# One pass for the first tile of a decoder layer: projection, attention, gMLP and the samples' scores together, and weights in half chunks for the other tiles

## The chip, the cores and the metric

The kernel runs on one core of one Trainium2 chip. The metric is the device time of one execution, in microseconds (us). The median of three runs of the kernel before is 3998.2 us (3997.87 to 4001.17).

## What is computed

One layer of a decoder, in f32, for a prompt of 512 rows and for 8 samples of one row each with a cache of earlier rows. Cut from the reference:

```
sh1, sc1, gt1, sh2, sc2, gt2 = ada_mod(c, w_ada, b_ada)      # silu(c) @ w_ada + b_ada
h = rms_norm(x, norm_g[0]) * (1 + sc1) + sh1
proj = h @ w_in                                             # 2048 x 5632
q, k, v, gu, gv = jnp.split(proj, ...)                      # 3 x 1536, 2 x 512
att = ...  # 3 groups of 8 heads, dilations 1, 4, 16, 129 keys a row; softmax over groups
           # samples: the same, with keys and values from the caches
gvn = layer_norm(gelu(gv)); gm = gelu(gu) * (tril(w_s) @ gvn + b_s)   # chunks of 128 rows
x = x + gt1 * rms_norm(concat(att, gm) @ w_out, norm_g[1])
h = rms_norm(x, norm_g[2]) * (1 + sc2) + sh2
x = x + gt2 * rms_norm(peer(h, w_q, sub_keys, expert_u, expert_v), norm_g[3])   # 128 gathered experts a row
```

Other outputs are the rows of k and v, and the normalised gv of the samples.

## The kernel before, in words

The prompt is four tiles of 128 rows. Tile 0 goes first, together with the 8 samples (`FIRST`, 136 columns), so that gathers of its experts can run beside the stages of tiles 1 to 3. `program` (L2353) calls the stages one after the other; a stage allocates its buffers and semaphores and gives each engine a list of its own, and a following stage starts after the one before has ended. In order, with their stretches in the profiled run: `modulation_stage` (0 to 106.9 us), `projection_stage` "proj1" (L429; to 355.5), `mixer_stage` "mix1" (L579; to 476.4), `output_stage` and `routing_stage` for tile 0 (to 740.5), `front_stage` "front2" (L1095; projection, attention and gMLP of tiles 1 to 3 in one pass, to about 1447), output and routing for those, and `expert_stage`.

All loads of weights are issued by SP, on one hardware queue that serves them in the order of issue. w_in comes in 22 chunks of 256 columns (`CK`), 2048 KB each, into two buffers. TensorE (PE) makes of one chunk two steps of 128 columns: 16 products in which the weights are stationary and the 136 rows move, so that a step gives transposed columns. Between the steps it also multiplies the modulation's weights: the class `Modulation` (L124) cuts w_ada into chunks of four parts, 2048 KB each; `load` (L160) issues a part, `multiply` (L167) makes its 16 products, `fold` (L181) adds bias and gain on DVE. In the projection there are 16 parts, one after each of the first 16 chunks. The buffers of the parts are freed by one semaphore for each position in a chunk (`part_used[q]`).

`TurnedProduct` (L373) carries a step on: ScalarE copies the transposed columns from PSUM (`copy`), PE turns them back, one step later (`turn_back`, L400), and DVE copies the turned rows to `out` (`place`, L418, the copy itself L420). For the columns of k, ScalarE makes a second copy, `kperm`, with the rows in the order of tiles 1 to 3. SP stores each chunk of `out` in DRAM (`proj_d`), prompt and samples, and at the end the four pieces of kperm (`kT_d`). Chunks come in the order of the columns: q, k, v, gu, gv.

`mixer_stage` then reads from `proj_d` what it needs: for the prompt's tile q, k, v and the gMLP input, turned once more by PE; for the samples each row of q, broadcast to 128 partitions (`qb`, 768 KB), and the cached keys (`k_s`, three pieces of 256 KB a sample) and values (`v_s`, issued by GpSimd). For each of the 8 heads there is a chain: PE makes the scores, DVE adds the mask and takes the maximum (L847 and the lines ahead of it), ScalarE makes the exponentials, PE turns the probabilities, ScalarE copies them, PE mixes the values, DVE normalises. In the same loop DVE makes the product of one sample's keys with its q (`product_of`, L780) and sums it (`sums_of`). The gMLP's Gelu, and its Sqrt (L908), run ahead of the heads. GpSimd builds the masks and masks w_s (L724). The stage ends with the samples' softmax and mixing: the scores are turned (L1034), a sample's own key is scored apart and brought over through DRAM (`self_d`), eight groups of products with the cached values follow, and the result is stored in `mix_d`.

`front_stage` already has the form of one pass for tiles 1 to 3 (W = 384 columns): its steps follow the class `Blocks` (first half of the heads: q, k, v; second half; then gMLP), weights in two buffers, `block_done` freeing one (SP, L1217 to L1225), and PE waiting for a chunk ahead of its first step (L1600 to L1605). GpSimd issues gathers of experts beside it.

## Time and profile before

| | |
|---|---|
| runs | 3998.2 us median, 3997.87 to 4001.17 |
| profiled execution, its own time | 3998.13 us |
| its span, first to last instruction | 3996.4 us |
| mean granted clock of TensorE | 0.919 of full speed |
| busy: PE, DVE, GpSimd, ScalarE | 3067.9, 2125.6, 1258.2, 870.9 us |
| moved by DMA | 1468.95 MB, mean 368 GB/s |

How to read it: a busy time is the sum of an engine's instructions over the whole span, in which stages with different limits follow each other, so the shares of one stretch say more than those of the whole. The granted clock is 1 at 2.4 GHz and 0.5 at 1.2 GHz. The DMA share is the mean busy share of the core's 16 DMA engines in a stretch.

### The profile page before, as it was taken

How to read it: one execution, taken by the hardware profiler on the slowest of the kernel's cores; microseconds unless marked ns; L12 is line 12 of the kernel's file. 1: busy time of each engine (PE TensorE's matmuls, PEld its weight loads, DVE VectorE, ACT ScalarE, POOL GpSimd, SP SyncE). 2: the span in 40 equal slices, each digit the busy share in tenths (PEclk: the TensorE clock that was granted, in tenths of full speed). 3: DMA queues.
4: the chain of work that ended last, by engine and by line, in shares of the span. 5: the costliest groups of instructions: out<-in, count | busy, mean ns of one | idle time of the engine just before them, and what ended most of it. 6: DMA issues, size and time to landing. Idle time of an engine off the chain costs nothing.

```text
span 3996.4 us, 34700 instructions
## 1 busy us (share of the span) xinstructions
PE 3067.9 (77%) x11650; PEld 1682.4 (42%) x11650; DVE 2125.6 (53%) x3294; ACT 870.9 (22%) x2175; POOL 1258.2 (31%) x1130
## 2 busy tenths in 40 slices
PE   4795576578999979689777777777777787777775
PEld 2674465445565568555332222233323232222221
DVE  1112512377776645655555555566666665555543
ACT  1001101212254431211222222222222222222212
POOL 0001000133344214234444433333444343433432
PEclk8897598789999979889899999999999999999998
DMA  9997598699999779789899999999999999999997
GB/s 377 367 346 244 174 323 297 219 373 372 331 340 362 249 278 396 278 329 382 343 421 422 422 422 422 422 422 422 422 422 422 422 421 422 422 422 422 422 422 311
DMA packets 406670, 1468.95 MB, mean 368 GB/s; under 512 B 43449, under 2 KB 231201, under 8 KB 266009
## 3 DMA queue, kind: packets, MB, share of 16 engines
q0 software_dynamic: 152848, 1098.41, 66.9%
q1 hardware_dynamic: 228802, 355.55, 25.3%
q10 hardware_dynamic: 24896, 13.39, 1.1%
q8 instruction: 71, 1.16, 0.1%
q14 instruction: 53, 0.43, 0.0%
HBM read 1432.21 MB, written 39.86 MB: 368 GB/s over the span
## 4 chain that ended last, share of the span: by engine, by line
issue 24%; POOL 14%; DMA 13%; DVE 1%; ACT 0%; POOLq 0%; PE 0%; SPq 0%; DVEq 0%; ACTq 0%; PEldq 0%
DMA slots_u<-in_expert_u_dram,experts 11%; POOL slots_u L2146 6%; POOL exp_v_more L2147 4%; POOL slots_v L2147 3%; DMA slots_u<-in_expert_u_dram,exp_experts_s 1%; DVE slots_u L547 0%; DMA exp_gain_s<-mods_d 0%; DVE exp_y L2168 0%; POOLq L2142 0%; DVE exp_y L2169 0%; PE exp_acc L2344 0%; ACT exp_acc L2246 0%; ACT exp_y L2245 0%; ACT L2248 0%; DVE exp_onehot L1889 0%
## 5 line engine op out<-in xcount | busy, mean ns | idle before, releaser
L2296 PE MATMUL exp_acc<-slots_v,exp_diag 128*128 128x512 f32 x1600 | 758.2, 620 | 258.2 <-ACT exp_diag L2236 246.1
L2296 PE MATMUL exp_acc<-exp_v_more,exp_diag 128*128 128x512 f32 x1568 | 751.6, 630 | 214.5 <-ACT exp_diag L2236 214.1
L547 DVE CUSTOM_DVE_ANT_0 slots_u<-slots_u,exp_h_odd 128x2048 f32<-128x2048 f32 x256 | 586.7, 2292 | 538.4 <-DMA slots_u<-in_expert_u_dram,experts 535.9
L2146 POOL DMA_INDIRECT slots_u<-in_expert_u_dram,experts x392 | 383.3, 978 | 1056.6 <-DVE slots_dots L547 967.1
L547 DVE CUSTOM_DVE_ANT_0 slots_u<-slots_u,slots_h 128x2048 f32<-128x2048 f32 x256 | 584.5, 2289 | 243.8 <-DMA slots_u<-in_expert_u_dram,experts 210.1
L2296 PEld LDWEIGHTS exp_acc<-slots_v,exp_diag 128*128 128x128 f32 x1600 | 297.5, 195 | 719.1 <-ACT exp_diag L2236 403.1
L2296 PEld LDWEIGHTS exp_acc<-exp_v_more,exp_diag 128*128 128x128 f32 x1568 | 300.3, 199 | 664.6 <-issue 458.6
L1605 PE MATMUL front_low<-front_hT,front_w 128*128 128x384 f32 x1408 | 492.5, 500 | 45.8 <-DMA front_w<-in_w_in_dram 45.1
L553 ACT ACTIVATE slots_gelu<-slots_dots 128x1 f32<-128x1 f32 x520 | 105.5, 203 | 1607.3 <-DVE slots_dots L547 1597.4
L534 POOL DMA_INDIRECT slots_u<-in_expert_u_dram,experts x120 | 228.4, 1903 | 681.5 <-DVE slots_sum L567 633.7
L567 DVE SCALAR_TENSOR_TENSOR slots_sum<-slots_v,slots_weight,slots_sum 128x2048 f32<-128x2048 f32 x116 | 272.0, 2345 | 186.8 <-ACT slots_weight L560 185.8
L1605 PEld LDWEIGHTS front_low<-front_hT,front_w 128*128 128x128 f32 x1408 | 264.1, 194 | 214.6 <-DMA front_w<-in_w_in_dram 48.8
L2147 POOL DMA_INDIRECT slots_v<-in_expert_v_dram,experts x196 | 237.9, 1214 | 60.2 <-issue 60.2
L2028 PE MATMUL route_acc<-hT,route_w 128*128 128x136 f32 (+1 forms) x1024 | 232.9, 389 | 24.7 <-DMA route_w<-in_w_q_dram 24.6
L2147 POOL DMA_INDIRECT exp_v_more<-in_expert_v_dram,experts x196 | 187.4, 956 | 61.9 <-issue 61.9
L391 PE MATMUL proj_product_acc<-hT,w 128*128 128x136 f32 x1408 | 178.0, 286 | 31.7 <-DMA w<-in_w_in_dram 24.4
L2028 PEld LDWEIGHTS route_acc<-hT,route_w 128*128 128x128 f32 x1024 | 159.7, 194 | 100.0 <-DMA route_w<-in_w_q_dram 32.7
L391 PEld LDWEIGHTS proj_product_acc<-hT,w 128*128 128x128 f32 x1408 | 171.8, 196 | 40.8 <-DMA w<-in_w_in_dram 32.0
L1822 PE MATMUL out_acc<-out_w,hT 128*128 128x256 f32 x768 | 177.3, 396 | 12.4 <-DMA out_w<-in_w_out_dram 12.4
L1822 PEld LDWEIGHTS out_acc<-out_w,hT 128*128 128x128 f32 x768 | 153.1, 200 | 36.4 <-DMA out_w<-in_w_out_dram 9.5
L535 POOL DMA_INDIRECT slots_v<-in_expert_v_dram,experts x120 | 156.5, 1304 | 36.6 <-issue 36.6
L2236 ACT ACTIVATE exp_diag<-ident,slots_weight 128x128 f32<-128x128 f32 x396 | 158.9, 401 | 12.9
(372 smaller groups left out, 2382.1 us busy)
## 6 DMA issues: line engine op xcount, KB each, us to landing
w<-in_w_in_dram SPq DMA_DIRECT2D x22, 2048.0 KB, 14.2
front_w<-in_w_in_dram SPq DMA_DIRECT2D x22, 2048.0 KB, 23.9
ada_ada_w<-in_w_ada_dram SPq DMA_DIRECT2D x16, 2048.0 KB, 23.9
proj_ada_w<-in_w_ada_dram SPq DMA_DIRECT2D x16, 2048.0 KB, 17.3
out_w<-in_w_out_dram SPq DMA_DIRECT2D x16, 2048.0 KB, 18.6
route_w<-in_w_q_dram SPq DMA_DIRECT2D x16, 2048.0 KB, 20.8
out_ada_w<-in_w_ada_dram SPq DMA_DIRECT2D x8, 2048.0 KB
route_ada_w<-in_w_ada_dram SPq DMA_DIRECT2D x8, 2048.0 KB, 19.6
```

The source lines that it names most:

```text
L391: last = self.nc.tensor.matmul(self.acc[b][:, 0:self.W], self.w[:, j, k, b * P:(b + 1) * P], self.hT[:, k, :], start=(k == 0), stop=(k == ...
L534: pool.indirect_dma_start(self.u[:, j], None, self.U, at).then_inc(self.u_in[j], 16)
L535: pool.indirect_dma_start(self.v[:, j], None, self.V, at).then_inc(self.v_in[j], 16)
L547: self.nc.vector.tensor_tensor_reduce(u, u, h2, 1.0, 0.0, ALU.mult, ALU.add, self.dots[:, e:e + 1])\
L567: self.nc.vector.scalar_tensor_tensor(self.sum[:], self.v[:, j], self.weight[:, j:j + 1], self.sum[:], ALU.mult, ALU.add).then_inc(self.v_ ...
L1605: last = nc.tensor.matmul(acc[s % 2][:, 0:W], w[:, c % 2, k, s % 2 * P:(s % 2 + 1) * P], hT[:, k], start=(k == 0), stop=(k == KD - 1))
L1822: last = nc.tensor.matmul(acc[t][0:n, 0:CK], hT[:, k, c:c + n], w[:, j, k, :], start=(k == 0), stop=(k == KD - 1))
L2028: last = nc.tensor.matmul(acc[b][:, 0:W], w[:, j, k, b * P:(b + 1) * P], hT[:, k, :], start=(k == 0), stop=(k == KD - 1))
L2146: pool.indirect_dma_start(slots.u[:, j], None, slots.U, at).then_inc(slots.u_in[j], 16)
L2147: pool.indirect_dma_start(v_of(k % VR), None, slots.V, at).then_inc(v_in[k % VR], 16)
L2236: nc.scalar.activation(diag[:, e], ident[:], ACT.Copy, scale=slots.weight[:, j:j + 1])\
L2296: last = nc.tensor.matmul(acc[:, c * N:(c + 1) * N], lhsT, rows[:, c * N:(c + 1) * N], **flags)
```

## The change

`projection_stage` and `mixer_stage` give way to one `first_stage`. It walks the 44 steps in the order of `Blocks`: 18 steps (9 chunks) of q, k and v for the heads 0 to 3 of each group, 18 for the heads 4 to 7, then eight of gMLP: g, g, u, u, g, g, u, u. q and k stay on the chip as transposed columns (`qT`, `kT`), v as turned rows. The 8 heads' pieces (scores, turning of probabilities, mixing) stand inside the steps 20 to 23 and 37 to 42 (`UNIT_STEPS`), between a step's 16 products. For q only the samples' columns are turned back. Stored in `proj_d` are k and v of the prompt's tile and all of the samples' q, k and v. The samples' products with the cached keys stand in DVE's steps 29 to 36. A chunk's store is issued by SP three chunks later, behind that chunk's weights and part; the loads of cached keys and q rows, the stores of kperm, the samples' own scores and the 24 loads of cached values (now on SP) stand at fixed chunks. The modulation's 16 parts are spread over the first 36 steps, in a ring of two buffers. Gelu, Exp and Sqrt of ScalarE now mix in the steps 37 to 44. GpSimd issues 20 small loads, clears buffers and makes the masks; its last instruction masks w_s, and PE waits for that ahead of everything else in the stage.

In `front_stage` a chunk of weights comes in two halves of 1024 KB, eight of the sixteen products' rows each: the first half's buffer is free when the eighth product of the chunk's second step is done (`half_used`), and PE waits for the second half at the ninth product of the chunk's first step.

`Modulation` takes a ring of single parts, with one semaphore for their use: eight in the modulation stage, two in the new stage, four in the output and routing stages of tile 0 (the same number of bytes as before there). `modulation_stage` loads the first two chunks of w_in by `Blocks`. The classes `Blocks` and `Slots` only move. The core of the diff:

```diff
...
+        self.w = m.sb("ada_w", [P, ring, self.KP, self.WIDE])
...
+        n = i * self.PARTS + q
+        after(eng, self.part_used, n - self.ring + 1)
         c, k = self.first + i, slice(q * self.KP, (q + 1) * self.KP)
-        eng.dma_start(self.w[:, i % self.buffers, k], self.w_view[:, k, c * self.WIDE:(c + 1) * self.WIDE])\
-           .then_inc(self.w_in[i % self.buffers][q], 16)
+        eng.dma_start(self.w[:, n % self.ring], self.w_view[:, k, c * self.WIDE:(c + 1) * self.WIDE])\
+           .then_inc(self.w_in[n % self.ring], 16)
...
-        last.then_inc(self.part_used[q], 1)
-        if q == self.PARTS - 1:
-            pe.wait_ge(self.part_used[q], i + 1)
-            pe.sem_inc(self.chunk_done, 1)
...
+        last.then_inc(self.part_used, 1)
...
-        dve.wait_ge(self.chunk_done, i + 1)
+        dve.wait_ge(self.part_used, self.PARTS * (i + 1))
...
+        ada = Modulation(m, nc, condT, w_ada, b_ada, norm_g, mods_d, 0, ADA_FIRST, 8, [low[:, 0], low[:, 1]])
...
+                col = Blocks().column(2 * j)
+                sp.dma_start(w[:, j], w_in[0].rearrange("(k p) n -> p k n", p=P)[:, :, col:col + CK])\
...
+    RING = 2
+    LAST_PART = 2 * HALF
+    UNIT_STEPS = (20, 21, 22, 23, 37, 38, 39, 40, 41, 42)
+    at_step = {s: pos for pos, s in enumerate(UNIT_STEPS)}
+    PRODUCTS = 29
...
+        ada = Modulation(m, nc, *ada_inputs, mods_d, ADA_FIRST, ADA_SECOND, RING, [])
+        PARTS = ada.count * ada.PARTS
+        parts_at = lambda s: range(PARTS * min(s, LAST_PART) // LAST_PART, PARTS * min(s + 1, LAST_PART) // LAST_PART)
+        qT, kT = m.sb("qT", [P, PLANES, W]), m.sb("kT", [P, PLANES, W])
...
+        ada_room = ada.w[:].rearrange("p s k n -> p (s k n)")
+        v_of = [ada_room[:, b * ATT:(b + 1) * ATT] for b in range(5)] + [k_s[:, 0], k_s[:, 1], qb[:, 0]]
...
+            def load_key(b):
+                if b >= 2:
+                    sp.wait_ge(S["q_used"], b - 1)
                 for g in range(GROUPS):
+                    sp.dma_start(k_s[:, b % 2, g * GW:(g + 1) * GW], cached(g, b, 0)).then_inc(sk_in[b % 2], 16)
...
+            next_part = RING
+            for c in range(2, STEPS // 2 + 3):
+                sp.wait_ge(S["block_done"], min(2 * c - 2, STEPS))
+                if c < STEPS // 2:
+                    sp.dma_start(w[:, c % 2], w_view[:, :, B.column(2 * c):B.column(2 * c) + CK])\
+                      .then_inc(w_ready[c % 2], 16)
+                while next_part < PARTS and next_part - RING < parts_at(min(2 * c - 3, STEPS)).stop:
+                    ada.load(sp, next_part // ada.PARTS, next_part % ada.PARTS)
+                    next_part += 1
+                store(c - 3) if c - 3 >= 0 and c - 3 < STEPS // 2 else None
+                if c == 4:
+                    load_key(0)
+                    load_key(1)
+                if c == 15:
+                    samples_stored(12)
+                    load_q(0)
+                    load_q(1)
+                if 16 <= c < 19:
+                    for b in (2 * c - 30, 2 * c - 29):
+                        load_key(b)
+                        load_q(b)
+                if c == 18:
+                    samples_stored(15)
+                    sp.dma_start(own[:].rearrange("b a c -> b (a c)"), proj_d[SEQ:TOK, 0:V0]).then_inc(S["own_in"], 16)
+                    sp.wait_ge(S["kperm_set"], PLANES)
+                    for r in range(NT):
+                        sp.dma_start(kT_d.rearrange("a c r i -> c a r i")[:, :, r, 0:P // NT], kperm[:, :, r])\
+                          .then_inc(S["kperm_stored"], 16)
+                if c == 20:
                     sp.wait_ge(S["self_set"], 1)
                     sp.dma_start(self_d[0], oself[:].rearrange("b h g -> b (h g)")).then_inc(S["self_stored"], 16)
                     sp.wait_ge(S["self_stored"], 16)
                     with nc.allow_non_contiguous_dma(reason="one score of each row and group"):
                         sp.dma_start(srow[:, :, P:P + 1], self_d[0].rearrange("b (h g o) -> (b h) g o", g=GROUPS, o=1))\
                           .then_inc(S["self_in"], 16)
+                if c == 21:
+                    sp.wait_ge(ada.part_used, PARTS)
+                    for b in range(5):
+                        load_value(b)
+                    sp.wait_ge(S["q_used"], NS)
+                    for b in range(5, NS):
+                        load_value(b)
+                    samples_stored(18)
...
+            pool.dma_start(wn[:], w_s[0].rearrange("h q p -> q h p")).then_inc(S["g_const"], 16)
...
+            ada.load_vectors(pool)
+            with nc.allow_non_contiguous_dma(reason="four weights of one position"):
+                for h in range(GM_HEADS):
+                    pool.dma_start(w00[:, h, :], bcast(w_s[0, h, 0:1, 0:1], NS)).then_inc(S["s_const"], 16)
+                    pool.dma_start(b00[:, h, :], bcast(b_s[0, h:h + 1, 0:1], NS)).then_inc(S["s_const"], 16)
...
+            for tile in (gv, gu, gst, pT, sample_of_row):
+                nc.gpsimd.memset(tile[:], 0.0).then_inc(S["zeroed"], 1)
+            nc.gpsimd.memset(eps[:], EPS).then_inc(S["zeroed"], 1)
+            chain = Chain(pool, S["masks"])
+            chain.link(nc.gpsimd.memset(mask[:], 0.0))
...
+            pool.wait_ge(S["g_const"], 16 * 4)
             nc.gpsimd.affine_select(out=wn[:], in_=wn[:], compare_op=ALU.is_ge, fill=0.0, base=0,
+                                    pattern=[[0, GM_HEADS], [-1, P]], channel_multiplier=1).then_inc(S["w_masked"], 1)
...
+                if kind == "q":
+                    nc.scalar.copy(qT[:, B.plane(b)], acc[b % 2][:, 0:W]).then_inc(S["copied"], 1)
+                    return
+                if kind == "k":
+                    nc.scalar.copy(kperm[:, B.plane(b)], acc[b % 2][:, 0:P].rearrange("p (i r) -> p r i", r=NT))\
+                        .then_inc(S["kperm_set"], 1)
+                    nc.scalar.copy(kT[:, B.plane(b)], acc[b % 2][:, 0:W]).then_inc(S["copied"], 1)
+                    return
+                after(act, S["turned"], b)
+                nc.scalar.activation(colT[:], acc[b % 2][:, 0:W], ACT.Gelu_apprx_tanh if kind in "gu" else ACT.Copy)\
+                    .then_inc(S["copied"], 1)
...
+            for s in range(STEPS + 3):
+                if 0 < s <= STEPS:
+                    take(s - 1)
+                if s in at_step:
+                    position(at_step[s])
+                if 2 <= s < STEPS + 2 and B.kind(s - 2) == "g":
+                    root(head_of(s - 2))
+                if 3 <= s < STEPS + 3 and B.kind(s - 3) == "u":
+                    store_gm(head_of(s - 3))
+                if s == STEPS:
+                    ada.store(act)
...
+            def place(b):
+                kind, a = B.kind(b), b // 2
+                dve.wait_ge(S["turned"], b + 1)
+                half = slice(b % 2 * P, (b % 2 + 1) * P)
+                if kind in "qkv":
+                    after(dve, stored_s[a % 2], 16 * (a // 2))
+                    if kind == "k":
+                        after(dve, stored_k[a % 2], 16 * chunks_before(a, "k", a % 2))
+                        nc.vector.tensor_copy(kn[:, a % 2, half], psB[:, 0:P])
+                    if kind == "v":
+                        col = B.column(b) - V0
+                        nc.vector.tensor_copy(v[:, col:col + P], psB[:, 0:P])
+                    nc.vector.tensor_copy(sn[:, a % 2, half], psB[0:NS, P:2 * P]).then_inc(S["placed"], 1)
...
+            for s in range(STEPS + 3):
+                if 0 < s <= STEPS:
+                    place(s - 1)
+                if s in at_step:
+                    position(at_step[s])
+                if PRODUCTS <= s < PRODUCTS + NS:
+                    product_of(s - PRODUCTS)
+                if PRODUCTS < s <= PRODUCTS + NS:
+                    sums_of(s - PRODUCTS - 1)
+                if s == PRODUCTS + NS:
+                    own_keys()
+                if 2 <= s < STEPS + 2 and B.kind(s - 2) == "u":
+                    gated(head_of(s - 2))
+                if 3 <= s < STEPS + 3 and B.kind(s - 3) == "g":
+                    normalise(head_of(s - 3))
+                if 2 <= s < STEPS + 2 and B.kind(s - 2) == "g":
+                    centre(head_of(s - 2))
+                for n in parts_at(s - 1) if s else ():
+                    if n % ada.PARTS == ada.PARTS - 1:
+                        ada.fold(dve, n // ada.PARTS)
...
+            pe.wait_ge(S["w_masked"], 1)
...
+            def turn_back(b):
+                kind = B.kind(b)
+                src = {"q": qT[:, B.plane(b)], "k": kT[:, B.plane(b)]}.get(kind, colT[:])
+                pe.wait_ge(S["copied"], b + 1)
+                after(pe, S["placed"], b)
+                if kind != "q":
+                    nc.tensor.transpose(psB[:, 0:P], src[:, 0:P], ident[:])
+                nc.tensor.transpose(psB[0:NS, P:2 * P], src[:, P:W], ident[:]).then_inc(S["turned"], 1)
...
+            for s in range(STEPS):
+                c, pos = s // 2, at_step.get(s)
+                if s % 2 == 0:
+                    pe.wait_ge(w_ready[c % 2], 16 * (c // 2) + 16)
+                after(pe, S["copied"], s - 1)
+                for k in range(KD):
+                    last = nc.tensor.matmul(acc[s % 2][:, 0:W], w[:, c % 2, k, s % 2 * P:(s % 2 + 1) * P], hT[:, k],
+                                            start=(k == 0), stop=(k == KD - 1))
+                    if pos is not None:
+                        if k == 2 and pos < HEADS:
+                            score(pos)
+                        if k == 6 and 0 <= pos - 1 < HEADS:
+                            turn_probs(pos - 1)
+                        if k == 12 and 0 <= pos - 2:
+                            mix(pos - 2)
+                    if k == 1 and s >= 4 and B.kind(s - 4) == "g":
+                        spatial(head_of(s - 4))
+                    if k == 9 and s:
+                        turn_back(s - 1)
+                last.then_inc(S["block_done"], 1)
+                for n in parts_at(s):
+                    ada.multiply(pe, n // ada.PARTS, n % ada.PARTS)
+            turn_back(STEPS - 1)
...
+            def load_half(c, a):
+                k = slice(a * KD // 2, (a + 1) * KD // 2)
+                sp.dma_start(w[:, c % 2, k], w_view[:, k, B.column(2 * c):B.column(2 * c) + CK])\
+                  .then_inc(w_ready[c % 2][a], 16)
+            load_half(0, 0)
+            load_half(0, 1)
...
             for c in range(1, STEPS // 2):
                 if c >= 2:
+                    sp.wait_ge(S["half_used"], c - 1)
+                load_half(c, 0)
+                if c >= 2:
                     sp.wait_ge(S["block_done"], 2 * c - 2)
-                sp.dma_start(w[:, c % 2], w_view[:, :, B.column(2 * c):B.column(2 * c) + CK])\
-                  .then_inc(w_ready[c % 2], 16)
+                load_half(c, 1)
...
                 if s % 2 == 0:
-                    pe.wait_ge(w_ready[c % 2], 16 * (c // 2) + 16)
+                    pe.wait_ge(w_ready[c % 2][0], 16 * (c // 2) + 16)
                 after(pe, S["copied"], s - 1)
                 for k in range(KD):
+                    if s % 2 == 0 and k == KD // 2:
+                        pe.wait_ge(w_ready[c % 2][1], 16 * (c // 2) + 16)
                     last = nc.tensor.matmul(acc[s % 2][:, 0:W], w[:, c % 2, k, s % 2 * P:(s % 2 + 1) * P], hT[:, k],
                                             start=(k == 0), stop=(k == KD - 1))
+                    if s % 2 and k == KD // 2 - 1:
+                        last.then_inc(S["half_used"], 1)
...
+        ada = Modulation(m, nc, *ada_inputs, mods_d, ADA_FIRST + ADA_SECOND, ADA_THIRD, 4, [m.ps("ada_acc", [P, 512])])\
...
+        ada = Modulation(m, nc, *ada_inputs, mods_d, Modulation.CHUNKS - ADA_FOURTH, ADA_FOURTH, 4, [m.ps("ada_acc", [P, 512])])\
...
-            projection_stage(nc, "proj1", FIRST, ident, hT, w, w_ready, mods_d, w_in, proj_d, kT_d, ada_inputs)
-        mixer_stage(nc, "mix1", FIRST, 1, ident, proj_d, cache, gm_ln_g, gm_ln_b, w_s, b_s, mix_d, self_d, outs)
+            first_stage(nc, "first", ident, hT, w, w_ready, mods_d, w_in, proj_d, kT_d, cache, gm_ln_g, gm_ln_b, w_s, b_s,
+                        mix_d, self_d, outs, ada_inputs)
...
```

## Rows read from the trace of the kernel before

**Rows 1.** windows: stretch, length, busy us (instructions) by engine, PEclk, DMA, GB/s
```profile
106.90:355.50 248.60, 213.37 (x2008) 190.09 (x2008) 30.95 (x112) 13.98 (x56) 4.40 (x8) 0.95 0.93 322
...
355.50:476.40 120.90, 52.42 (x223) 35.98 (x223) 67.94 (x108) 22.47 (x43) 16.60 (x36) 0.54 0.56 199
...
425.00:450.00 25.00, 15.69 (x67) 14.20 (x67) 24.65 (x37) 5.83 (x16) 0.00 (x0) 0.50 0.68 242
...
825.00:852.00 27.00, 0.22 (x2) 0.05 (x1) 23.64 (x36) 4.73 (x11) 11.27 (x8) 0.57 1.02 413
...
1446.70:3996.40 2549.70, 1952.94 (x4772) 897.06 (x4772) 1486.61 (x2244) 556.01 (x1547) 980.54 (x902) 0.95 0.97 399
```

**Rows 2.** timeline of PE in the projection: start, length, instructions, idle before
```profile
106.92 10.12 PE L391 MATMUL proj_product_acc<-hT,w 128*128 128x136 f32 x64 [6.58 <-PEq L58]
...
195.57 3.97 PE L391 MATMUL proj_product_acc<-hT,w 128*128 128x136 f32 x32 [1.14 <-DMA w<-in_w_in_dram]
...
203.62 1.91 PE L173 MATMUL proj_ada_acc<-proj_ada_w,condT 128*9 128x256 f32 x32
...
206.73 3.97 PE L391 MATMUL proj_product_acc<-hT,w 128*128 128x136 f32 x32 [1.20 <-DMA w<-in_w_in_dram]
...
303.03 3.87 PE L391 MATMUL proj_product_acc<-hT,w 128*128 128x136 f32 x32
...
310.98 3.97 PE L391 MATMUL proj_product_acc<-hT,w 128*128 128x136 f32 x32
```

**Rows 3.** timeline at the mixer's end, all engines
```profile
436.69 1.75 DVE L780 TENSOR_TENSOR mix_prod<-mix_k_s,mix_qb 128x1536 f32<-128x1536 f32 x1
...
446.62 1.75 DVE L780 TENSOR_TENSOR mix_prod<-mix_k_s,mix_qb 128x1536 f32<-128x1536 f32 x1
...
453.21 0.82 PE L1034 MATMUL mix_psP<-ident,mix_s 128*64 128x128 f32 x3 [2.46 <-DVE mix_s L784]
...
476.39 0.72 SPq L1666 DMA_DIRECT2D out_xin<-mix_d  x2
```

**Rows 4.** DMA issues, projection and mixer: count, KB each, us to landing
```profile
mix_k_s<-in_cache_kv_dil_dram SPq DMA_DIRECT2D x24, 256.0 KB, 5.9
...
mix_qb<-proj_d SPq DMA_DIRECT2D x8, 768.0 KB, 6.4
...
mix_srow<-self_d SPq DMA_DIRECT2D x1, 0.8 KB, 2.4
```

**Rows 5.** timeline of POOL, start of the projection and in the mixer
```profile
107.40 0.57 POOL L153 DMA_DIRECT2D proj_ada_bias<-in_b_ada_dram  x1 [100.82 <-POOLq L58]
...
373.43 0.63 POOL L724 TENSOR_SCALAR_AFFINE_SELECT mix_wn<-mix_wn 128x512 f32<-128x512 f32 x1 [4.63 <-DMA mix_b<-in_b_s_dram]
...
374.80 0.74 POOL L730 MEMSET mix_pT<- 128x768 f32 x1
```

**Rows 6.** groups by line and shape, projection and mixer: busy, mean ns | idle
```profile
L780 DVE TENSOR_TENSOR mix_prod<-mix_k_s,mix_qb 128x1536 f32<-128x1536 f32 x8 | 14.0, 1748 | 0.0
...
L847 DVE TENSOR_REDUCE mix_top<-mix_scores 128x1 f32<-128x384 f32 x8 | 4.4, 553 | 0.3
...
L420 DVE COPY proj_out<-proj_product_back 128x128 f32<-128x128 f32 x44 | 12.8, 292 | 210.1 <-PE proj_product_back L403 209.9
...
L908 ACT ACT_TABLE_LOAD x2 | 2.6, 1283 | 0.2 <-POOL mix_near L732 0.2
```

**Rows 7.** waits of PE in tiles 1 to 3: total us, times, longest
```profile
PE front_low L1605 <- DMA front_w<-in_w_in_dram: 45.1, 6, 26.8
```

**Rows 8.** timeline of SP and PE in tiles 1 to 3
```profile
804.57 22.67 SPq L1222 DMA_DIRECT2D front_w<-in_w_in_dram  x2
...
851.95 40.35 PE L1605 MATMUL front_low<-front_hT,front_w 128*128 128x384 f32 x118 [26.78 <-DMA front_w<-in_w_in_dram]
...
904.39 10.49 PE L1605 MATMUL front_low<-front_hT,front_w 128*128 128x384 f32 x32
...
915.15 10.49 PE L1605 MATMUL front_low<-front_hT,front_w 128*128 128x384 f32 x32
```

884 lines of the change are left out of this document (363 added, 521 removed).

## The prediction, made before the change was run

> **What bounds the kernel now.** I read the stretches first [rows 1]. The profiled run took 3998.1 us by its own clock (span 3996.4 and 1.7 around it), level with the median 3998.2 of the runs shown, so the sum below is made against 3998.1. The last stretch, 2550 us that are mostly the experts, runs at a DMA share of 0.97; no edit is in it, so it only moves to an earlier or later place. The two stretches that the change fuses take 248.6 us (projection, PE 86% busy, DMA 0.93) and 120.9 us (mixer, PE 43%, DMA 0.56, clock 0.54): the mixer is a chain of waits with idle engines, and it holds nothing that fills them.
>
> Then the order of PE's work in the projection [rows 2]. While the modulation parts run, a chunk starts every 11.16 us (195.57 to 206.73) and each waits 1.1 to 1.2 us for its weights: two 2048 KB loads and 136 KB of stores pass in that time, 379 KB per us, so one load is worth 5.4 us. Without parts a chunk takes PE 7.95 us (303.03 to 310.98), a part 1.91. The stretch is thus bound by DMA first and by PE later, close to balance in both.
>
> The mixer's end [rows 3] is a serial tail: from the turning of the samples' scores (453.21) to the next stage's first load (476.39) 23.2 us.
>
> **The change, part by part.**
>
> *Start.* PE now enters the stage with its first product at 106.92. In the new stage PE first waits for the masked w_s, and the instruction that masks it is the last of GpSimd's list: 4 + 8 + 8 DMA issues at 0.57 (11.4), six memsets (about 3.0: 0.74 for 768 elements, two have 1024), five small mask operations (2.1, an estimate from these two rows' sizes) and the masking itself (0.63) [rows 5], begun at 107.4: 124.5, with the turning of w_s 125.6. Everything of PE is queued behind it, and SP with it, since the third chunk's load waits for PE's first: +18.7 us. Only two modulation parts load meanwhile. The bounds are +16 and +22.
>
> *Chunks 0 to 15.* Removed is nothing of PE's 7.95. The 16 parts spread over 18 chunks instead of 16: PE 7.95 + 0.89 x 1.91 = 9.7 a chunk; DMA 5.4 + 0.93 x 5.4 + 0.2 of smaller stores = 10.6, so DMA again sets the pace once its initial lead is used up. Chunk 0 takes 10.1 (cold, as now), chunks 1 to 3 take 9.7 each: 164.8. Twelve chunks at 10.6: 292. The first two keys (1536 KB) are hidden in the lead; the first two q rows (1536 KB) are not: +4. A head now passes every 4.97 us (two between 436.69 and 446.62 [rows 3]), and PE is busy 15.7 of 25 us at clock 0.50 [rows 1]: 3.1 us a head, 1.6 at the full clock. Steps 20 to 23 get four such pieces, partly beside DMA: +3. Chunk 16 starts at 299.
>
> *Chunks 16 to 18.* SP loads two keys and two q rows in each, 3072 KB by [rows 4] = 8.1 us, in the same queue as the weights: 18.7 a chunk. DVE's product of a sample (1.75) and its sums (as many elements) [rows 6] wait for them, and DVE's copies, which PE's turning back needs, are queued behind; SP's next key waits for the product, and the next weights are behind it. These waits are the same bytes seen from other engines, so I count them once. At 18 no part is left, but the four stores of kperm in 128-byte runs come ahead of chunk 19's weights: below 2 (their 768 KB), above 6.4 (what a transfer of as many KB takes to land [rows 4]), I take 4. 299 + 18.7 + 18.7 + 17.5 = 354. For q and k the bounds are 8.1 and 8.9 (the mixer moves 199 GB/s at a share of 0.56, so 347 KB per us at 1).
>
> *Steps 38 to 43.* The six heads of the second half, the gMLP and the samples' own scores fall together. PE alone would need 3.97 + 1.6 = 5.6 a step. But PE's turning back waits for ScalarE's copy of the step before; ScalarE is held by the Sqrt, which waits for DVE's variance; DVE comes to that only after its copies (2 x 0.29), the head's mask and maximum (0.55 each) and five gMLP operations. Added to a Gelu table load of 1.28 [rows 6] this loop is about 8 us in gMLP steps and 5.5 in others. I take 6.6: 40 for six steps, 6 for the last gMLP head, 2 for the wait on the stored attention half. Between the ends 5.6 and 11.0 (low clock) it stands nearer the lower, as [rows 2] keep the clock up through waits of 1 us. PE is done at 402.
>
> *Tail.* 23.2 as now, less 1.5 for a warmer clock: 424. The values (6144 KB, 16 us) start at step 40 and land about 388, before they are needed at about 405. Removed with the old mixer are its reads of q, k, v, gMLP input and their turning; all of it was beside or inside the 120.9 us. The stage ends at 424 instead of 476.4: **-52**.
>
> *Half chunks for tiles 1 to 3.* PE waits 45.1 us for weights there in six waits, 26.8 in the longest [rows 7]: chunk 2, issued at 804.57, is there at 851.95 [rows 8], while the gathers fill the DMA (1.02 from 825 on [rows 1]). A PE step is 10.76 us (904.39 to 915.15). With halves the first load goes out 5.4 us earlier, and the second half is needed 5.4 us later: up to 10.7 of the 26.8, and all of the other 18.3 if the queue has room. A full queue hands PE's gain to the gathers' loss, so of the 18.3 I take a quarter: 10.7 + 4.6 = **-15**, bounds 0 and -29. An extra issue of 0.4 us on SP is hidden: its queue waits for PE.
>
> *Rings of four or eight parts* in the other stages hold the same bytes in the same order: 0.
>
> Sum: 3998.1 - 52 - 15 = **3931**.
>
> What speaks against the change is ScalarE: in steps 37 to 44 it goes from Gelu to Exp to Sqrt and back, some 15 table loads. The row has 1283 ns each, with 0.2 us idle ahead of two [rows 6]; six of them lie on the loop above, the rest in ScalarE's waits. The Trainium skill (ScalarE: Activation LUTs, What ACT_TABLE_LOAD costs, and Table sets: the hidden batching unit) says to batch by table set and puts a switch at 2.66 us, 1.38 of it a drain. By that the 15 would cost 40 us instead of 19 and the sum would be about 3951. The row's idle time shows no such drain.
>
> **The rivals.**
> - *All table loads on the path.* If none hides, nine more add 11.5 us: 3943. For it: ScalarE's copy gates PE. Against: ScalarE's share in the projection is 6% [rows 1], so it mostly waits. The page named above would have this and more. Chance 0.09.
> - *The queue never idles.* From the third chunk's load (135.6) on some 91,000 KB remain: 240 us, 376; with the last products and the tail 400, and -20 in tiles 1 to 3: 3902. Against: the loops of steps 38 to 43. 0.17.
> - *A loop through the samples' stores.* DVE's copy of chunk a waits until chunk a-2's store has landed, which SP now issues one chunk later, behind a weight chunk and a part: 10.8 and some 2.4 [rows 4] to land, then 7.8 of PE until SP goes on: 21 for two chunks, just in time. With one load more in the queue it is 26.4: 2.6 a chunk more, over 12 chunks +31: 3962. 0.21.
> - *Slower: TensorE stays at its low clock.* The mixer has 0.54 with PE 43% busy [rows 1]. If the new waits hold 1.2 GHz in the fused stage, a chunk takes 2 x 9.7 = 19.4 for 10.6: 12 x 8.8 + 2 + 6 x (11.0 - 6.6) = +134: 4065. Half of it, for half the stage, gives back the 67. It decides from there on. Against: [rows 2], which run on at 3.97 a step after waits of 1.2. 0.05.
> - *The change gives back what it takes:* the store loop, the low clock in the last six steps and nothing in tiles 1 to 3: 3931 + 31 + 18 + 15 = 3995. 0.05.
>
> **How the numbers follow.** My forecast has 0.43 and is the likeliest single case. 0.2%, 8 us, is about what a measurement of this kernel can tell from no change. Faster by more: 0.43 + 0.09 + 0.17 + 0.21 = 0.90; the same 0.05; slower 0.05. The range leaves out the last two cases and the outer part of the store loop and of the idle-free queue: 3896 to 3972; the bounds of steps 38 to 43 (-6, +26) and of tiles 1 to 3 (-14, +15) are inside.
>
> **What would show it.** Right: PE's first product of the stage at 124 to 127, released by GpSimd; chunk starts 10 to 11 us apart up to step 32, then about 19; steps 38 to 43 at 6 to 7; the output stage's first load at 415 to 435; waits for weights in tiles 1 to 3 of 25 to 35 us in all, the longest about 16. Wrong: chunk starts of 13 us with DVE waiting for a store; a granted clock near 0.5 in the chunks; table loads with idle time of over 1 us; or a later stage that grows by what the first one loses.

## The result and the profile after

The changed kernel takes 3976.96 us (median of four runs, 3974.72 to 3981.69) against 3999.68 for the kernel before (four runs, 3997.87 to 4006.04): 0.9931 of it, with a 95% interval of 0.9916 to 0.9946. It is faster by 23 us, where 67 were forecast, and the time lies outside the stated range.

The stages show where. The first is counted from 106.9 us, the end of the modulation; each of the others begins with SP's first load. The lengths come from the timelines of SP in the two profiled executions (span before 3996.4, after 3974.2 us; the changed kernel's own time was 3976.05).

| stage | before | after | difference | forecast |
|---|---|---|---|---|
| projection and mixer, or first_stage | 369.5 | 336.8 | -32.7 | -52 |
| output, tile 0 | 146.8 | 145.0 | -1.8 | 0 |
| routing, tile 0 | 117.3 | 117.3 | 0 | 0 |
| tiles 1 to 3, front_stage | 711.3 | 700.7 | -10.6 | -15 |
| output, tiles 1 to 3 | 256.0 | 276.0 | +20.0 | 0 |
| routing, tiles 1 to 3 | 204.5 | 208.6 | +4.1 | 0 |
| experts | 2084.1 | 2082.8 | -1.3 | 0 |

Half of the miss lies in stages that the prediction put at nothing. First the fused stage, in windows of the changed kernel with the columns of [rows 1], and PE's waits in it (total, times, longest):

```profile
106.90:125.00 18.10, 0.00 (x0) 0.00 (x0) 0.83 (x3) 0.00 (x0) 15.75 (x32) 0.50 0.90 272
125.00:150.00 25.00, 24.95 (x229) 22.54 (x233) 3.00 (x12) 2.01 (x7) 0.00 (x0) 0.93 0.46 149
150.00:175.00 25.00, 21.70 (x186) 18.24 (x182) 1.51 (x6) 1.48 (x7) 0.00 (x0) 0.86 1.06 380
250.00:275.00 25.00, 23.45 (x226) 20.27 (x226) 4.37 (x13) 4.79 (x16) 0.00 (x0) 1.00 0.81 281
...
333.00:352.00 19.00, 13.64 (x100) 11.49 (x100) 7.70 (x8) 0.57 (x2) 0.00 (x0) 0.82 1.05 386
...
421.00:443.70 22.70, 13.07 (x67) 3.31 (x65) 9.79 (x17) 1.99 (x3) 0.01 (x1) 0.80 0.04 7
```

```profile
PE first_ps L907 <- POOL first_wn L674: 23.5, 1, 23.5
PE first_ps L945 <- DVE first_sn L782: 22.1, 12, 3.9
PE first_ps L960 <- DMA w<-in_w_in_dram: 11.8, 5, 8.5
PE first_ps L945 <- ACT first_colT L697: 6.5, 3, 4.5
PE first_ps L946 <- DVE first_sn L782: 5.0, 2, 3.3
```

PE stands idle to 125, as forecast; then, between 125 and 150, the queue of loads is at a share of 0.46. It is full from 150 to about 235 and falls again to 0.81 in the steps 20 to 23. PE's timeline gives the marks (start, length, instructions, idle before):

```profile
125.05 1.12 PE L907 MATMUL first_ps<-ident,first_wn 128*128 128x128 f32 x4 [23.54 <-POOL first_wn L674]
...
160.20 0.37 PE L946 MATMUL first_ps<-ident,first_qT 128*8 128x128 f32 x1 [3.30 <-DVE first_sn L782]
160.36 2.93 PE L960 MATMUL first_ps<-hT,w 128*128 128x136 f32 x12
163.22 3.36 PE L175 MATMUL first_ps<-first_ada_w,condT 128*9 128x256 f32 x32
...
186.81 0.45 PE L945 MATMUL first_ps<-ident,first_kT 128*128 128x128 f32 x1 [3.41 <-DVE first_sn L782]
...
314.23 2.58 PE L960 MATMUL first_ps<-hT,w 128*128 128x136 f32 x20
...
333.18 4.25 PE L960 MATMUL first_ps<-hT,w 128*128 128x136 f32 x20 [2.17 <-DMA w<-in_w_in_dram]
...
352.49 2.58 PE L960 MATMUL first_ps<-hT,w 128*128 128x136 f32 x20 [0.56 <-DMA w<-in_w_in_dram]
...
371.70 1.73 PE L960 MATMUL first_ps<-hT,w 128*128 128x136 f32 x6 [8.53 <-DMA w<-in_w_in_dram]
```

First product at 125.05 (forecast 125.6), chunk 16 at 314.2 (299), the chunks 16 to 18 take 19.0, 19.3 and 19.2 (18.7, 18.7, 17.5). The rows at 160.36 and 163.22 show PE behind a wait of 3.3 us: twelve matmul instructions (two for each product of a step) take 2.93 us where others take 1.55, a part 3.36 where it takes 1.91 [rows 2]; the granted clock of that window is 0.86. The steps 38 to 43 run from 371.70 to 412.2, 40.5 us where 39.6 were forecast, and the tail from there on ends at 443.69, 22.8 after the turning of the scores (21.7).

In tiles 1 to 3 the waits for weights of [rows 7] fell from 45.1 to 21.7 us. Part of that came back as a wait for the folds that are loaded from `proj_d`, which was 0.7 us in the kernel before:

```profile
PE front_low L1609 <- DMA front_w<-in_w_in_dram: 21.7, 3, 15.8
PE front_low L1544 <- DMA front_arena<-proj_d: 9.5, 1, 9.5
```

And the output stage of tiles 1 to 3, PE's chunks of weights in the kernel before and then in the changed kernel, same columns (one chunk is x96; the chunks are numbered from 0):

```profile
1471.68 44.45 PE L1822 MATMUL out_acc<-out_w,hT 128*128 128x256 f32 x192 [4.13 <-DMA out_w<-in_w_out_dram]
1518.97 44.72 PE L1822 MATMUL out_acc<-out_w,hT 128*128 128x256 f32 x192 [2.84 <-DMA out_w<-in_w_out_dram]
1566.80 44.70 PE L1822 MATMUL out_acc<-out_w,hT 128*128 128x256 f32 x192 [3.11 <-DMA out_w<-in_w_out_dram]
1613.80 43.39 PE L1822 MATMUL out_acc<-out_w,hT 128*128 128x256 f32 x192 [2.31 <-DMA out_w<-in_w_out_dram]
```

```profile
1427.59 44.13 PE L1828 MATMUL out_acc<-out_w,hT 128*128 128x256 f32 x192 [3.19 <-DMA out_w<-in_w_out_dram]
1473.17 20.99 PE L1828 MATMUL out_acc<-out_w,hT 128*128 128x256 f32 x96 [1.46 <-DMA out_w<-in_w_out_dram]
1508.14 63.85 PE L1828 MATMUL out_acc<-out_w,hT 128*128 128x256 f32 x288 [13.98 <-DMA out_w<-in_w_out_dram]
1587.66 44.32 PE L1828 MATMUL out_acc<-out_w,hT 128*128 128x256 f32 x192 [15.67 <-DMA out_w<-in_w_out_dram]
```

Eight chunks of 22 us each. Before, the waits are 2 to 4 us; after, chunk 3 comes 14.0 us late and chunk 6 15.7. What happens at the first of them is seen on three engines, ScalarE, GpSimd and (as windows) the DMA share in the last column but one:

```profile
1494.70 0.29 ACT L1062 ACTIVATE slots_weight<-slots_gelu,gates 128x1 f32<-128x1 f32 x1
1516.77 0.37 ACT L1736 COPY out_y<-out_acc 128x256 f32<-128x256 f32 x1 [21.77 <-PE out_acc L1828]
```

```profile
1500.79 0.94 POOL L1037 DMA_INDIRECT slots_v<-in_expert_v_dram,experts  x1 [0.30 <-issue]
1520.73 0.94 POOL L1036 DMA_INDIRECT slots_u<-in_expert_u_dram,experts  x1 [19.00 <-DVE slots_sum L1069]
```

```profile
1471.70:1508.10 36.40, 21.00 (x97) 18.17 (x96) 18.25 (x12) 3.07 (x12) 13.06 (x9) 0.85 1.03 406
1514.00:1520.00 6.00, 6.00 (x29) 5.31 (x28) 2.35 (x1) 0.77 (x3) 0.00 (x0) 1.00 0.43 170
```

ScalarE's list has a gate of the experts' sums and a copy of PE's result in turn, so while PE waits for weights ScalarE waits for PE (21.77 us), DVE's sum waits for ScalarE, and GpSimd issues no gather for 19 us. The queues run dry (0.43 from 1514 to 1520) just when PE goes on. Chunk 3 itself was issued at 1471.74, behind two loads of residual rows, and took 36.4 us under a share of 1.03:

```profile
1451.44 6.93 SPq L1678 DMA_DIRECT2D out_xin<-in_x_prompt_dram  x2
1471.74 22.82 SPq L1685 DMA_DIRECT2D out_w<-in_w_out_dram  x2
```

The gathers' queue (q0) had most of the DMA engines' time. Its share and that of SP's queue (q1) between 1472 and 1508, and then in the kernel before between 1516 and 1541, where chunk 3 took 24.6 us and GpSimd paused for 10.8 us between two gathers (packets, MB, share):

```profile
q0 software_dynamic: 1501, 10.89, 73.8%
q1 hardware_dynamic: 2721, 3.72, 29.0%
...
q0 software_dynamic: 924, 6.70, 65.0%
q1 hardware_dynamic: 2281, 3.39, 38.2%
```

### The profile page after: what moved, and what is told of

It reads as the page before. It is cut to its first block, busy times and chain, and to the rows that moved or that the text cites. A ratio compares the mean times of both kernels' runs of the same rounds, so it can differ in the third digit from the quotient of the medians.

```text
span 3974.2 us, 34607 instructions
## 1 busy us (share of the span) xinstructions
PE 3056.8 (77%) x11614; PEld 1675.8 (42%) x11614; DVE 2123.0 (53%) x3289; ACT 884.4 (22%) x2189; POOL 1252.7 (32%) x1119
## 4 chain that ended last, share of the span: by engine, by line
issue 25%; POOL 14%; DMA 13%; DVE 1%; ACT 0%; POOLq 0%; PE 0%; SPq 0%; DVEq 0%; ACTq 0%; PEldq 0%
DMA slots_u<-in_expert_u_dram,experts 11%; POOL slots_u L2152 6%; POOL exp_v_more L2153 4%; POOL slots_v L2153 3%; DMA slots_u<-in_expert_u_dram,exp_experts_s 1%; DVE slots_u L1049 0%; DMA exp_gain_s<-mods_d 0%; DVE exp_y L2174 0%; POOLq L2148 0%; DVE exp_y L2175 0%; PE exp_acc L2350 0%; ACT exp_acc L2252 0%; ACT exp_y L2251 0%; ACT L2254 0%; DVE exp_onehot L1895 0%
## 5 line engine op out<-in xcount | busy, mean ns | idle before, releaser
L1609 PE MATMUL front_low<-front_hT,front_w 128*128 128x384 f32 x1408 | 490.1, 499 | 22.4 <-DMA front_w<-in_w_in_dram 21.7
L960 PE MATMUL first_ps<-hT,w 128*128 128x136 f32 x1408 | 192.6, 293 | 11.8 <-DMA w<-in_w_in_dram 11.8
L960 PEld LDWEIGHTS first_ps<-hT,w 128*128 128x128 f32 x1408 | 181.0, 201 | 21.7 <-DMA w<-in_w_in_dram 13.8
## 6 DMA issues: line engine op xcount, KB each, us to landing
route_ada_w<-in_w_ada_dram SPq DMA_DIRECT2D x8, 2048.0 KB, 19.3
```

Source lines behind the costliest of these rows:

```text
L960: last = nc.tensor.matmul(acc[s % 2][:, 0:W], w[:, c % 2, k, s % 2 * P:(s % 2 + 1) * P], hT[:, k], start=(k == 0), stop=(k == KD - 1))
L1609: last = nc.tensor.matmul(acc[s % 2][:, 0:W], w[:, c % 2, k, s % 2 * P:(s % 2 + 1) * P], hT[:, k], start=(k == 0), stop=(k == KD - 1))
```

## The experiments

Stage lengths below are read as in the table above. Profiles of the same first stage differ by up to 2 us from run to run (336.7, 336.8, 338.1 and 338.5; mean 337.5, with which the changed ones are compared). The runs e5 to e10 are single executions with one profile each, so a difference of 3 us there is not far above that spread.

**e1: more buffers for the stores.** The prediction's rival of a loop through the samples' stores, which PE's waits seem to bear out: 27.1 us for DVE's copies. In some 20 of them the copy had itself waited for a store; in the other 6.7 it stood behind the samples' products.

```diff
-        kn, sn = m.sb("kn", [P, 2, CK]), m.sb("sn", [NS, 2, CK])
+        NB = 4
+        kn, sn = m.sb("kn", [P, NB, CK]), m.sb("sn", [NS, NB, CK])
...
```

> The changed kernel with four buffers in place of two for the rows that DVE writes and SP stores (kn, sn). Theory: in chunks 0 to 15 PE's turning back waits 27.1 us for DVE, which waits for the store of two chunks earlier; with four buffers these waits vanish, the step-32 product starts at about 300 us instead of 314.2, the output stage's first load comes at 428 to 431 instead of 443.7. Rival: the stretch is held by DMA bytes and the wait for stores only shows it; then PE waits as long for weights instead, and the stage still ends at 441 to 444.

The first stage took 337.6 us: no gain. PE's waits in it:

```profile
PE first_ps L962 <- DMA w<-in_w_in_dram: 22.0, 9, 8.5
PE first_ps L947 <- DVE first_sn L784: 16.9, 4, 6.8
...
PE first_ps L175 <- DMA first_ada_w<-in_w_ada_dram: 3.3, 3, 1.4
```

The waits for stores ahead of step 30 are gone (four are left, behind the samples' products), and waits for weights and parts stand in their place, 22.0 and 3.3 us. Chunk 16 starts at 313.1 instead of 314.2. The theory falls: without the waits for stores PE waits for the queue of loads, and the stage is as long.

**e2 and e3: each half of the change alone.** e2 puts the new `front_stage` into the kernel before, e3 the old one into the changed kernel.

> The kernel before with the half chunks of tiles 1 to 3 alone. Theory: the fused pass of tiles 1 to 3 takes 700 to 703 us instead of 711.3 (the halves alone bring the 10.6 of the changed kernel), PE waits about 22 us for weights there instead of 45.1. Of the output stage behind it, two theories: if the half chunks leave the gathers in a worse state, it takes about 276 us instead of 256 and the whole gains nothing or loses (3998 to 4010); if its length hangs on how loads and gathers happen to meet, it may be anything between 250 and 280.

> The changed kernel with whole chunks again in tiles 1 to 3. Theory: the first stage still ends 32 to 33 us earlier than before, tiles 1 to 3 take 711 us as before. The output stage of tiles 1 to 3: 256 us if the half chunks are what lengthens it (total about 3966), between 250 and 280 if it is how loads and gathers meet.

e2: tiles 1 to 3 700.9 us, the output stage behind them 266.8, the whole 0.9971 (0.9959 to 0.9983) of before. e3: first stage 338.5, tiles 1 to 3 714.4, output stage 276.9, the whole 0.9938 (0.9921 to 0.9956). The half chunks are not what lengthens the output stage; it is longer without them too. Their 10 us hold in the mean: over all profiles tiles 1 to 3 take 703.9 to 714.4 us with whole chunks (five, mean 709.8) and 694.1 to 701.4 with halves (ten, mean 699.4), so a single pair of profiles can miss the gain by some us.

**e4: later loads of what is not weights** in the output stage of tiles 1 to 3.

```diff
-                if c == 2:
+                if c == 2 and product:
                     load_x()
-                if c == 4:
+                if c == 4 and product:
                     load_mods(sp, mods_d, GT1, vec[GT1], mod_in[GT1])
-                if c == 5 and not ada:
-                    load_mods(sp, mods_d, SC2, vec[SC2], mod_in[SC2])
+            if not product:
+                load_mods(sp, mods_d, GT1, vec[GT1], mod_in[GT1])
+                load_x()
+                load_mods(sp, mods_d, SC2, vec[SC2], mod_in[SC2])
```

> The changed kernel; in the output stage of tiles 1 to 3 the loads of the residual rows, of the gate and of the scale (4 MB) are issued behind the last chunk of weights instead of ahead of chunks 3, 5 and 6. Theory: those loads, beside gathers, make chunks 3 and 6 late (PE waits 14.0 and 15.7 us), and through ScalarE's list PE's waits stop the gathers; with them gone PE waits under 15 us for weights in all and the stage takes 245 to 258 us instead of 276, the total 3950 to 3960. Rival: the gathers alone starve the weights; then PE still waits over 25 us and the stage takes 270 to 285.

(`product` exists in the stage of tile 0 alone, which keeps the old order.) 252.4 us instead of 276.0, and the whole 0.9851 (0.9819 to 0.9882). PE's waits for weights are 11.1 us in all:

```profile
1427.23 44.33 PE L1830 MATMUL out_acc<-out_w,hT 128*128 128x256 f32 x192 [3.56 <-DMA out_w<-in_w_out_dram]
1473.61 41.71 PE L1830 MATMUL out_acc<-out_w,hT 128*128 128x256 f32 x192 [2.05 <-DMA out_w<-in_w_out_dram]
1518.79 44.63 PE L1830 MATMUL out_acc<-out_w,hT 128*128 128x256 f32 x192 [3.48 <-DMA out_w<-in_w_out_dram]
1565.44 43.39 PE L1830 MATMUL out_acc<-out_w,hT 128*128 128x256 f32 x192 [2.01 <-DMA out_w<-in_w_out_dram]
```

**e5: the same edit on the kernel before.**

> The kernel before with the late loads of e4_extras_late alone. Theory: the output stage of tiles 1 to 3 is then freed of what makes its weights late, whatever lies ahead of it, so it takes 248 to 256 us here too, against 256.0 in the kernel before, where loads and gathers happened to meet well: the total gains 0 to 8 us. Rival: the late loads bring the same 24 us on every kernel; then the stage takes about 232.

248.5 us. With those loads out of the way the stage takes the same on either kernel within 4 us. The kernel before gains 7.5 us by it against its first profile, and 15.5 against that of e11 below, so a part of the 24 us of e4 only makes good what the changed kernel had lost there.

**e6: a pause of 2.4 us.** ScalarE copies four times 128x512 ahead of the loop.

```diff
+                act.wait_ge(psT_free, 4 * NTL)
+                for i in range(4):
+                    after(act, pause, i)
+                    nc.scalar.copy(y[0:P, 0, 0:512].rearrange("p (a b) -> p a b", a=4), hT[:, 0:4, 0:P]).then_inc(pause, 1)
+                act.wait_ge(pause, 4)
```

> The kernel before with four extra copies (about 0.6 us each) on ScalarE ahead of its first product's copy in the output stage of tiles 1 to 3, so that the gathers begin 2.4 us later against the weights. Theory (how loads and gathers meet decides): the stage's 256 us change by much more than the 2.4 us put in, to 262 to 280, with one or two waits for weights of over 8 us. Rival (the length of this stage follows from the stages ahead, as their half chunks or the state of the gathers): it takes 256 to 259.

260.1 us, between the two theories. Chunk 3 was late by 13.3 us, which it was not in the profile of the kernel before, and chunk 6 was in time. That the pause made chunk 3 late is not shown: in e11, next, it is as late without one.

**e11 and e12: both kernels again**, unchanged, on the chip of e9 and e10.

> The kernel before, unchanged, once more. If the 256.0 us of its output stage of tiles 1 to 3 belong to one way of meeting of loads and gathers, this profile may show another, 260 to 270 us with a late chunk of weights and a stop of the gathers, and a total above 4005; if they belong to the kernel, it shows 255 to 257 again.

> The changed kernel, unchanged, once more, beside the kernel before on the same chip. The stages up to tiles 1 to 3 end as before, within 3 us (first stage at 441 to 446, tiles 1 to 3 698 to 702 us). If the late chunks 3 and 6 belong to this kernel's way of meeting, its output stage of tiles 1 to 3 takes 273 to 279 us again.

The kernel before now took 264.0 us for the stage, with chunk 3 late, and 4002.8 in all (ten runs from 4002.0 to 4015.7 us). The changed kernel took 275.5, with first stage 338.1 and tiles 1 to 3 701.2; its nine runs lie between 3945.8 and 3989.5, and the ratio on this chip is 0.9905 (0.9877 to 0.9933). PE's row of chunk 3 in the new profile of the kernel before, to be read against the four shown above:

```profile
1549.14 43.14 PE L1822 MATMUL out_acc<-out_w,hT 128*128 128x256 f32 x192 [16.87 <-DMA out_w<-in_w_out_dram]
```

It waits 16.87 us, where none waited over 4.13. So the good meeting of [rows 1]'s execution is not a property of the kernel before. Yet the changed kernel is not merely unlucky: with these loads in their old place the stage takes 273.4 to 279.1 us in the eight profiles with the new first stage (mean 275.9) and 256.0 to 266.8 in the four with the old one (mean 261.7). Some 14 of the 20 us go with the change; the other 6 belong to the one profile of the kernel before. What goes with a late chunk 3 can be read from all twelve profiles: the time between the gather that follows chunk 2 and the one before it, and how late chunk 3 came.

| profile | between the gathers, us | chunk 3 late by, us |
|---|---|---|
| e2, e9, e12 | 6.9 | 18.1, 18.0, 17.6 |
| e1 | 7.8 | 17.0 |
| e6, e11 | 8.2, 8.1 | 13.3, 16.9 |
| after | 8.6 | 14.0 |
| e3, e7, e10 | 9.6, 10.0, 10.3 | 13.2, 10.1, 9.9 |
| e8 | 11.2 | 9.1 |
| before | 13.0 | 0 |

6.9 us is the gathers' undisturbed pace. The order suggests that a chunk 2 that is a little late (0 to 3 us) makes PE, ScalarE and GpSimd pause a little, and that this pause lets chunk 3 through; no run set the pause by itself. With the extra loads behind the weights chunk 3 came in time even at 6.9 (e5). Chunk 6 shows the same pattern: it was late in all eight profiles with the new first stage (11.0 to 15.9 us), where the chunks 4 and 5 were late by 1.1 us at most, and in time in the four with the old one, where chunk 4 or 5 was late by 3.1 to 4.9. Why the new first stage leaves the chunks 4 and 5 in time stays open.

**e7 and e9: an earlier start.** In e7 GpSimd issues only four loads ahead of the masks; in e9 PE also turns w_s at step 5 instead of first.

```diff
+    TURN_W = 5
...
+                if s == TURN_W:
+                    pe.wait_ge(S["w_masked"], 1)
+                    for h in range(GM_HEADS):
+                        nc.tensor.transpose(psZ[:, h * P:(h + 1) * P], wn[:, h], ident[:])
...
```

> The changed kernel with GpSimd's small loads that nobody needs early (16 of 20) moved behind the masks, so that w_s is masked earlier. PE's first product then comes at about 115 us instead of 125.05. Theory (the queue of loads sets the pace from the third chunk on, and it is empty from about 118 to 135 because the third chunk's load waits for PE): the whole 9 to 10 us come through, and the output stage's first load is at 433 to 436 instead of 443.7. Rival (PE and DVE set the pace, or the stores): under 4 us come through, 440 to 444.

> The changed kernel; GpSimd makes the masks first (as in e7_mask_first), and PE turns w_s ahead of its sixth step instead of ahead of the first, so that PE's products begin at about 107 us, as in the kernel before. Theory (the queue of loads sets the pace and stands idle until PE lets the third chunk go): of the 18 us that PE starts earlier 12 to 16 come through, the output stage's first load is at 428 to 432 instead of 443.7. Rival (PE's steps, DVE's copies and the loads of keys and q set the pace later): under 8 us come through, 436 to 444.

e7: PE began at 120.2 and not at the expected 115, since the loads of w_s and its neighbours, beside two parts, landed only at 119.5; the stage took 332.8, -4.7 for 4.9 us of earlier start. e9: PE began at 108.3, the stage took 327.5, -10.0. So of the 17 us that PE starts earlier 10 come through, between the two expectations. The rest is lost early: PE now waits 5.5 us for the weights of chunk 2, which had been there when it began late, and from its first product to the start of chunk 6 it takes 75.2 us where the changed kernel took 69.6. The queue of loads is busier for it; the window of e9 between 125 and 150, where the changed kernel had a share of 0.46:

```profile
125.00:150.00 25.00, 19.47 (x165) 17.78 (x165) 1.11 (x4) 1.37 (x5) 4.15 (x9) 0.86 0.91 260
```

**e8: kperm's stores two chunks later.**

```diff
-                    sp.wait_ge(S["kperm_set"], PLANES)
-                    for r in range(NT):
-                        sp.dma_start(kT_d.rearrange("a c r i -> c a r i")[:, :, r, 0:P // NT], kperm[:, :, r])\
-                          .then_inc(S["kperm_stored"], 16)
                 if c == 20:
...
+                    sp.wait_ge(S["kperm_set"], PLANES)
+                    for r in range(NT):
+                        sp.dma_start(kT_d.rearrange("a c r i -> c a r i")[:, :, r, 0:P // NT], kperm[:, :, r])\
+                          .then_inc(S["kperm_stored"], 16)
```

> The changed kernel with the four stores of kperm issued two chunks later, behind the samples' own scores, where the queue is idle. Theory: they hold SP's queue for 12 us ahead of chunk 19's weights, for which PE waits 8.5 us; with them gone that wait is under 3 us and the output stage's first load comes at 435 to 440 instead of 443.7. Rival: the loads of keys and q rows ahead of them hold chunk 19 just as long, or DVE's products become the wait; then 441 to 445.

PE's wait for chunk 19 fell from 8.5 to 4.2 us and the stage to 334.4, -3.1; its first load behind came at 441.3. Half of the wait was due to the stores; the other half stayed, and the loads of keys and q rows are what is left ahead of chunk 19 in SP's list.

**e10: no table loads.** The Gelu and the Sqrt of the fused stage are computed as Exp, so the gMLP's part of the output is another function's.

```diff
-                nc.scalar.activation(colT[:], acc[b % 2][:, 0:W], ACT.Gelu_apprx_tanh if kind in "gu" else ACT.Copy)\
+                nc.scalar.activation(colT[:], acc[b % 2][:, 0:W], ACT.Exp if kind in "gu" else ACT.Copy)\
...
-                nc.scalar.activation(gst[:, 1], gst[:, 1], ACT.Sqrt, bias=eps[:], scale=1.0 / P).then_inc(S["g_root"], 1)
+                nc.scalar.activation(gst[:, 1], gst[:, 1], ACT.Exp, bias=eps[:], scale=1.0 / P).then_inc(S["g_root"], 1)
```

> The changed kernel with Exp in the place of the Gelu and the Sqrt of the fused stage (another function of the gMLP's values; the number of instructions stays), so that ScalarE loads no table in the steps 37 to 44. The prediction's theory (six table loads of 1.28 us lie on the loop of PE, ScalarE and DVE): steps 38 to 43 take 32 to 35 us instead of 40.5, and the output stage's first load comes 6 to 9 us earlier, at 435 to 438. Rival (ScalarE loads them while it waits): under 3 us, 441 to 444.

Steps 38 to 43 took 38.5 us instead of 40.5, and the stage 334.5, -3.0. The 15 loads of tables (changed kernel, groups by line: busy, mean ns, idle before) take 19.2 us of ScalarE, and without them the stage is only some 3 us shorter:

```profile
L697 ACT ACT_TABLE_LOAD x7 | 9.0, 1283 | 5.5 <-PE first_ps L946 5.4
L703 ACT ACT_TABLE_LOAD x4 | 5.1, 1283 | 0.1
L726 ACT ACT_TABLE_LOAD x4 | 5.1, 1283 | 1.0 <-ACT first_att L716 0.9
```

What fills these steps is PE, whose timeline in the changed kernel names 4.2 us of idle time in the 40.5 (0.93, 0.61, 1.55 and 1.08). One head there:

```profile
381.46 0.93 PE L916 MATMUL first_ps<-first_kT,first_qT 64*128 64x128 f32 x6
...
383.35 0.49 PE L924 MATMUL first_ps<-ident,first_scores 128*128 128x128 f32 x3
...
386.44 0.78 PE L934 MATMUL first_ps<-first_v,first_probsT 128*128 128x64 f32 x6
```

A head's three pieces are 0.93 + 0.49 + 0.78 = 2.2 us, so a step with all three is 3.97 for its own products [rows 2] + 2.2 + some 0.4 for turning: 6.6, and the gMLP's piece of 0.5 beside it.

**e13: e4, e8 and e9 together.**

> The changed kernel with three edits together: the late loads of e4_extras_late, the early start of e9_start_now, and the late stores of kperm of e8_kperm_late. Theory: the gains add where they are in different stages: first stage 325 to 328 us instead of 336.8, the output stage of tiles 1 to 3 247 to 254 instead of 276, total 3930 to 3942. As its weights no longer come late, its runs lie within 15 us of each other, where those of the changed kernel spread over 44. Rival (the lateness comes from the gathers and not from those loads, and moves elsewhere): total above 3950, spread over 25 us.

3932.49 us (3928.22 to 3939.05, five runs), 0.9809 (0.9793 to 0.9825) of the kernel before. First stage 321.2, tiles 1 to 3 701.4, their output stage 252.3. The gains add, no later stage gives them back, and the runs lie within 11 us. The windows of its two changed stages:

```profile
106.90:428.10 321.20, 259.69 (x2195) 220.88 (x2194) 95.42 (x215) 49.43 (x113) 15.74 (x32) 0.91 0.90 311
1391.40:1643.80 252.40, 191.20 (x864) 166.55 (x864) 137.96 (x90) 48.19 (x116) 72.13 (x49) 0.87 0.86 329
```

Over its whole length the first stage has the DMA at a share of 0.90 and PE 81% busy (259.69 of 321.20), so little idle time is left on the queue.

## Why the prediction was wrong, step by step

- **"No edit is in it, so it only moves"** (the stretches behind tiles 1 to 3, and with them the output stage) failed, with 23 of the 45 us between forecast and profile. The prediction named "a later stage that grows by what the first one loses" as a sign of being wrong, but gave it no cost and no chance. The output stage runs on two loops that share the DMA engines, weights for PE and gathers behind ScalarE, and the two met otherwise behind the new first stage. [rows 1] could not show it: one execution has one way. By e11 some 6 of the 20 us belong to the one profile of the kernel before, and some 14 go with the change in all its profiles; e4 and e5 show that the loads ahead of chunks 3, 5 and 6, moved together, are needed for it. How the first stage sets the meeting is not shown.
- **Start**: time and cause were right (125.05, released by GpSimd), the price was not: 18.7 us were put on the path, and taking 17 of them away brought 10.0.
- **Chunks 0 to 15** failed by 15 us. "DMA again sets the pace once its initial lead is used up": there is no lead, as a chunk is only issued when PE has used another, and the queue is at 0.46 to 150. So the first two keys, put at nothing as hidden in the lead, were issued at 160.9 into a full queue (their 1536 KB are 4.1 us at the prediction's 379 KB per us). Where the queue is full, with no keys or q rows in it, a chunk takes the 10.6 forecast: 42.1 us for the four from 195.9 to 238.0. PE's instructions behind the waits at 160.20 and 186.81 took 4.2 us more than elsewhere (the last 1.4 of them in 32 that took 5.26 for 3.87), and a head on PE takes 2.2 us and not the 1.6 that were halved from [rows 1] (2.4 for the four). How the 15 us divide among these is not shown.
- **The store loop** had a chance of 0.21 and most of its sign is in the profile, 27.1 us of waits and chunk starts up to 16 us apart; e1 shows that the stores are not the bound.
- **Chunks 16 to 18** were right to 2.6 us in 55, and kperm's 4 us are borne out: e8 takes 4.3 us off the wait ahead of chunk 19 and some 3 off the stage.
- **Steps 38 to 43** came out at the forecast time for another reason: the loop through six table loads does not hold them (e10), PE's own work does, 36 of the 40 us. That the sum met is luck: 6.6 a step stood for the loop, and PE alone was put at 5.6. The tables' rival (0.09) falls with it. The Trainium skill (ScalarE: Activation LUTs, What ACT_TABLE_LOAD costs) has a drain of 1.38 us beside each load; the trace has 0.1 us of idle ahead of four loads, 1.0 ahead of four and 5.5, ended by PE, ahead of seven, so no such drain shows.
- **Tail**: right within 1.1 us.
- **Half chunks**: right in kind, 10.6 for 15. PE's waits for weights fell by 23.4 us (45.1 to 21.7), but 8.8 us came back in the wait for the folds and some in smaller ones.

## What to carry to other kernels

A stage that nothing in the change touches can still change its length by 14 to 20 us, if two loops with waits on each other share its queues; before a small change is priced, look whether such a stage lies behind it, and take several profiles of it. A wait for a store, a copy or a table load that the profile names need not be the bound: here the queue was full beside the stores, and PE was busy beside the table loads. The cheapest test is to take the wait away and see which one takes its place. And a load that is issued only when an engine has used a buffer cannot use the time in which that engine stands still: an engine's late start costs the queue as well.
